# Output projection and first layer norm of a decoder layer: slabs, banks and the order of small work rearranged

## What was changed

The second slab of E2 (33) is split into the scratch and into unused columns of `x_high`, and not into the second slot of `w_high` and `w_low`; the squares keep four blocks for that, and not eight. Its high part is copied earlier. The query slabs 36 and 37 lie in crossed slots; slab 38 gets the high part from ScalarE and the low part from VectorE, in the buffer of the output slabs. In the last chunk E2 takes turns in four banks (2, 5, 0, 3) and not in two. The statistics of the second chunk come two blocks later. The low parts of the group norm (`gn_low`) are made one by one between the joins, and were made in fours.

```diff
@@ -68,6 +68,9 @@
 SUMMED = (0, 7, 14, 20)
+E2_LAST = ((2, "E2L"), (0, "E2M"))
+
+
 def times(n, banks):
     return {b: n * k for b, k in banks.items()}
...
@@ -112,7 +115,7 @@
           ("PM", {b: 3 for b in POOL_BANKS}, ()), ("E1", SIX, (5,)), ("GM", {6: 1}, ()),
           ("M0", ONE_EACH[0], ()), ("M1", ONE_EACH[1], ()), ("M2", ONE_EACH[2], ()), ("E1B", SIX, (5,)), ("GV", {6: 1}, ()),
           ("R0", ONE_EACH[3], ()), ("E1C", SIX, (5,)), ("R1", ONE_EACH[4], ()), ("E1D", SIX, (5,)), ("R2", ONE_EACH[5], ()),
-          ("E2", *HALVES), ("C1", LN_MEAN, ()), ("T1", SIX, ()),
+          ("E2", *HALVES), ("E2L", {2: 2, 5: 2}, (5,)), ("C1", LN_MEAN, ()), ("T1", SIX, ()), ("E2M", {0: 2, 3: 2}, (3,)),
           ("XQ", *LINEAR), ("ATT", {6: 6, 7: 5, 0: 5, 1: 8, 4: 8, 2: 8, 5: 8}, ()), ("DS", {DSCORE: 1}, (DSCORE,)),
           ("C2", {6: 1, 7: 1}, ()), ("DEC", {DTURNED: 1, DPICK: 1, 6: 2, 7: 2}, tuple(range(8))),
           ("XO0", {0: 1, 1: 1, 3: 1, 4: 1}, (1, 4)), ("XO1", {0: 3, 1: 3, 3: 3, 4: 3}, ()), ("XO2", {6: 4, 7: 4}, (6, 7)),
...
@@ -194,6 +197,8 @@
     out_high = at("w_out_high", [P, 2, SLAB], f32r, O_Q + CB * BLK * 4)
     out_low = at("w_out_low", [P, 2, SLAB], f32r, O_Q + CB * BLK * 4 + 2 * SLAB * 4)
     squares = at("squares", [P, NB, T], f32, O_XH)
+    turn1_high = at("w_turn1_high", [P, SLAB], f32r, O_S + 3 * T * 4)
+    turn1_low = xh[:, 4:8, CHUNKS[2][0]:CHUNKS[2][0] + 256]
     first_round = at("first_round", [P, T], f32r, O_S + 2 * T * 4)
     minus128 = at("minus_128", [P, P], f32r, O_PAR)
     late_high = at("w_late_high", [P, 6, SLAB], f32r, O_XH + 4 * T * 4)
...
@@ -724,10 +729,16 @@
         def out_split_low(n):
-            slot, (high, low) = n % 2, (wh, wl) if n < S_E2 + 2 else (out_high, out_low)
+            slot = n % 2
             pool.wait_ge(sem("out_w_high"), n - S_E2)
             pool.sem_inc(high_done, 1)
-            pool.tensor_tensor(low[:, slot, :], raw[:, slot, :], high[:, slot, :].bitcast(f32), ALU.subtract).then_inc(split_done, 1)
+            if n == S_E2 + 1:
+                pool.wait_ge(sem("x_restored"), NB)
+                pool.tensor_tensor(turn1_low, raw[:, slot, :].rearrange("p (a n) -> p a n", a=4),
+                                   turn1_high[:].bitcast(f32).rearrange("p (a n) -> p a n", a=4), ALU.subtract).then_inc(split_done, 1)
+            else:
+                pool.tensor_tensor(out_low[:, slot, :], raw[:, slot, :], out_high[:, slot, :].bitcast(f32), ALU.subtract)\
+                    .then_inc(split_done, 1)
         def squares_added(c, lo, hi):
...
@@ -749,19 +760,24 @@
         for n in range(S_E2 + 1, S_E2 + 4):
             out_split_low(n)
         squares_added(0, 1, NB)
+        split(S_XQ, 0, S_XQ // 2, MEM_SLABS, freed=S_E2, at=1)
         squares_added(1, 1, NB)
         ln_low(1, 0, 0, 4)
         squares_added(2, 1, 3)
-        split(36, 0, 18, MEM_SLABS, freed=S_E2 + 1)
+        ln_low(1, 0, 4)
         squares_added(2, 3, 5)
-        ln_low(1, 0, 4)
-        squares_added(2, 5, 7)
         pool.wait_ge(sem("out_w_high"), 4)
         pool.sem_inc(high_done, 1)
-        pool.tensor_tensor(wl[:, 1, :], raw[:, 1, :], wh[:, 1, :].bitcast(f32), ALU.subtract).then_inc(split_done, 1)
+        pool.tensor_tensor(wl[:, 0, :], raw[:, 1, :], wh[:, 0, :].bitcast(f32), ALU.subtract).then_inc(split_done, 1)
+        squares_added(2, 5, 7)
         ln_low(1, 1)
         ln_low(1, 2)
-        splits(38, 44)
+        pool.wait_ge(split_done, S_XQ + 3)
+        pool.sem_inc(high_done, 1)
+        split(S_XQ + 3, 1, S_XQ // 2 + 1, MEM_SLABS, at=0)
+        with pool.Fori(S_XQ // 2 + 2, S_XQ // 2 + 4) as i:
+            for p in range(2):
+                split(2 * i + p, p, i, MEM_SLABS, at=1 - p)
         for c, (a, z) in enumerate(CHUNKS):
             if c < 2:
                 pool.wait_ge(full[3 + c], FILLED["XQ"][3 + c] + 4)
...
@@ -1001,21 +1019,31 @@
                     elif n == 3:
                         last.then_inc(full[b], 1)
-        def half_chunk(stage, p, turn, k0, m, c, ready=None, slots=(wh, wl), pivoted=False):
+        def turn1_block(m, k):
+
+            i = m * 4 + k
+            return turn1_high[:, i * P:(i + 1) * P], turn1_low[:, i // 2, (i % 2) * P:(i % 2 + 1) * P]
+
+        def half_chunk(stage, p, turn, k0, m, c, ready=None, slots=(wh, wl), pivoted=False, block_of=None):
             a, z = CHUNKS[c]
             b = 3 * m + c
-            take(b, FREED[stage][b] + turn)
+            if stage == "E2" and c == 2:
+                b, stage = E2_LAST[turn % 2]
+                b += 3 * m
+                take(b, FREED[stage][b] + turn // 2)
+            else:
+                take(b, FREED[stage][b] + turn)
             for k in range(4):
                 if ready:
                     pe.wait_ge(sem("mix_low"), ready + k)
                 w = slice((m * 4 + k) * P, (m * 4 + k + 1) * P)
-                last = product(ps[b][:, 0:z - a], slots[0][:, p, w], slots[1][:, p, w], *q_parts(k0 + k, a, z), k == 0,
-                               k == 3 and not pivoted)
+                high, low = block_of(m, k) if block_of else (slots[0][:, p, w], slots[1][:, p, w])
+                last = product(ps[b][:, 0:z - a], high, low, *q_parts(k0 + k, a, z), k == 0, k == 3 and not pivoted)
             if pivoted:
                 pe.wait_ge(sem("first_round"), c + 1)
                 last = pe.matmul(ps[b][:, 0:z - a], minus128[:], first_round[:, a:z], start=False, stop=True)
-            last.then_inc(used if b == 5 else full[b], 1)
+            last.then_inc(used if m == 1 and c == 2 else full[b], 1)
         def half_slab(stage, n, p, turn, k0, blocks=(0, 1), ready=None):
...
@@ -1116,12 +1144,12 @@
             if turn == 0 and m == 1:
                 pe.wait_ge(sem("minus_set"), 1)
             half_chunk("E2", turn % 2, turn, 0, m, c, PB + CB * c + 1 if turn == m == 0 else None,
-                       (wh, wl) if turn < 2 else (out_high, out_low), turn + m > 0)
+                       (wh, wl) if turn < 2 else (out_high, out_low), turn + m > 0, turn1_block if turn == 1 else None)
             if turn == 0 and m == 1:
                 b = 6 + c % 2
                 take(b, FREED["C1"][b] + c // 2)
                 pe.matmul(ps[b][:, 0:z - a], minus128[:], first_round[:, a:z], start=True, stop=True).then_inc(full[b], 1)
-            if c and turn == 1 and m == 0:
+            if c and turn == c and m == 0:
                 ln_stats(1, c - 1)
         for c in range(3):
...
@@ -1137,8 +1165,11 @@
                 pe.wait_ge(sem("x_norm_low"), NB * (3 * (n - 1) + c) + k + 1)
             return ready
-        pair_by_chunks("XQ", S_XQ, x_normed(1), after=last_stats(1))
-        pairs("XQ", S_XQ, 1, 3, x_parts)
+        pair_by_chunks("XQ", S_XQ, x_normed(1), after=last_stats(1), crossed=True)
+        slab("XQ", S_XQ + 2, 0, 1, x_parts, slots=(out_high, out_low), slot=0)
+        slab("XQ", S_XQ + 3, 1, 1, x_parts, slot=0)
+        for p in range(2):
+            slab("XQ", S_XQ + 4 + p, p, 2, x_parts, slot=1 - p)
         def scores(t):
...
@@ -1689,18 +1720,23 @@
                     act.wait_ge(sem("gn_out"), CB * c + i)
                     act.copy(q[:, i - 1, 0, a:z], qf[:, i - 1, T + a:T + z]).then_inc(sem("mix_high"), 1)
+        def out_high_half(n):
+
+            slot = n % 2
+            act.wait_ge(sem(f"raw_in{slot}"), 16 * (n // 2 + 1 - MEM_SLABS // 4))
+            if n == S_E2 + 1:
+                act.wait_ge(split_done, S_E1)
+                high = turn1_high[:]
+            else:
+                act.wait_ge(used, {S_E2 + 2: S_E2, S_E2 + 3: S_E2, S_XQ + 1: S_E2 + 1, S_XQ + 2: S_E2 + 3}[n])
+                high = wh[:, 0, :] if n == S_XQ + 1 else out_high[:, slot, :]
+            act.copy(high, raw[:, slot, :]).then_inc(sem("out_w_high"), 1)
+
         gn_outputs(0)
+        out_high_half(S_E2 + 1)
         gn_outputs(1)
-
-        def out_high_half(n):
-
-            slot, high = n % 2, out_high if S_E2 + 2 <= n < S_XQ else wh
-            act.wait_ge(sem(f"raw_in{slot}"), 16 * (n // 2 + 1 - MEM_SLABS // 4))
-            act.wait_ge(used, S_E2 if n < S_XQ else S_E2 + 2)
-            act.copy(high[:, slot, :], raw[:, slot, :]).then_inc(sem("out_w_high"), 1)
-
-        out_high_half(S_E2 + 1)
         out_high_half(S_E2 + 2)
+        out_high_half(S_E2 + 3)
         def ln_1():
...
@@ -1708,22 +1744,22 @@
                 a, z = CHUNKS[c]
                 if c == 0:
                     act.wait_ge(sem("kv_low"), 2)
-                act.wait_ge(free[c], FREED["E2"][c] + 1)
+                act.wait_ge(free[c], FREED["E2L" if c == 2 else "E2"][c] + 1)
                 act.copy(first_round[:, a:z], xf[:, 0, a:z]).then_inc(sem("first_round"), 1)
             def square(c, lo, hi):
                 a, z = CHUNKS[c]
                 for j in range(lo, hi):
                     act.wait_ge(sem("row_joined"), NB * c + j + 1)
-                    act.activation(squares[:, j, a:z] if j else s[:, 1, a:z], xf[:, j, a:z], ACT.Square)\
```

(90 more changed lines are left out.)

## The computation

```python
def decoder_layer(x, conv_ctx, pool_ctx, mem_k, mem_v, pos0, ...):
    h = x @ w_in + b_in
    a, g, p = jnp.split(h, [D_CONV, 2 * D_CONV], axis=-1)
    u = a * jax.nn.sigmoid(g)
    o_conv, conv_new = conv_branch(u, ...)      # causal conv of 31 taps, group norm per token, silu
    o_pool, pool_new = pool_branch(p, ...)      # trailing means of 2/4/8/16 minus token, a map per group
    mix = jnp.concatenate([o_conv, o_pool], axis=-1) @ w_out
    x = layer_norm(DN_ALPHA * x + mix, ln1_g, ln1_b)
    x = layer_norm(DN_ALPHA * x + cross_attn(x, mem_k, mem_v, xq_w, xo_w), ln2_g, ln2_b)
    f = jnp.square(jax.nn.relu(x @ w1 + b1)) @ w2 + b2
    x = layer_norm(DN_ALPHA * x + f, ln3_g, ln3_b)
```

## Baseline

| | before |
|---|---|
| median of 3 runs | 1328.41 us (1328.33 to 1329.57) |
| profiled execution, its own time | 1329.45 us |
| its span | 1327.4 us |
| TensorE busy | 1276.9 us, 96% |
| VectorE busy | 892.4 us, 67% |
| GpSimd busy | 805.4 us, 61% |
| ScalarE busy | 550.8 us, 41% |

### Its profile

How to read it: one execution, slowest core, us unless ns; L and a number is a source line. 1 busy time by engine, 2 the same in 40 slices (tenths; PEclk the granted TensorE clock), 3 DMA queues, 4 the chain that set the end, 5 groups by cost and what they waited for, 6 DMA issues and landing times.

```text
span 1327.4 us, 22618 instructions
## 1 busy us (share of the span) xinstructions
PE 1276.9 (96%) x8960; PEld 1229.3 (93%) x8960; DVE 892.4 (67%) x1079; ACT 550.8 (41%) x1014; POOL 805.4 (61%) x612
## 2 busy tenths in 40 slices
PE   7999999998999999999999999999999999999995
PEld 7999978888899978989989999999999999989995
DVE  4899995677313853387964354434688899896767
ACT  5333444445412531145645554554644344422223
POOL 0796989656732823729363544545679999984522
PEclk9999999999999999999999999999999999999998
DMA  8222452010110375201232322324443322355012
GB/s 273 66 52 41 130 174 80 33 48 17 48 47 17 128 257 188 79 16 33 98 146 97 114 98 97 129 96 148 146 162 114 114 79 84 130 198 192 32 49 83
DMA packets 59037, 137.20 MB, mean 103 GB/s; under 512 B 21568, under 2 KB 27968, under 8 KB 56512
## 3 DMA queue, kind: packets, MB, share of 16 engines
q1 hardware_dynamic: 49184, 133.00, 28.8%
q10 hardware_dynamic: 9760, 2.93, 0.9%
HBM read 107.03 MB, written 28.88 MB: 102 GB/s over the span
## 4 chain that ended last, share of the span: by engine, by line
PE 55%; DVE 32%; issue 4%; POOL 4%; ACT 3%; DMA 2%; SPq 0%; DVEq 0%; ACTq 0%; POOLq 0%
PE bank L893 17%; PE bank L894 17%; PE bank L895 17%; DVE bank L2147 11%; DVE form_low L2634 3%; DVE ffn_sum L2666 2%; DVE weight_sums L2650 2%; POOL x_low L746 1%; DVE product_sums L2666 1%; DMA form_full<-hidden 1%; ACT x_full L1770 1%; DVE bank L2287 1%; DVE form_full L2628 1%; DVE w_raw L2650 1%; ACT x_high L1774 1%
## 5 line engine op out<-in xcount | busy, mean ns | idle before, releaser
L893 PE MATMUL bank<-x_high,w_high 128*128 128x384 f32 (+2 forms) x912 | 286.7, 314 | 14.9 <-DVE x_low L2134 7.7
L894 PE MATMUL bank<-x_low,w_high 128*128 128x384 f32 (+2 forms) x912 | 284.3, 312 | 0.0
L895 PE MATMUL bank<-x_high,w_low 128*128 128x384 f32 (+2 forms) x912 | 284.1, 312 | 0.0
L893 PE MATMUL bank<-form_high,w_high 128*128 128x264 f32 x672 | 192.3, 286 | 5.7 <-DVE ffn_sum L2666 3.4
L894 PE MATMUL bank<-form_low,w_high 128*128 128x264 f32 x672 | 191.5, 285 | 0.0
L895 PE MATMUL bank<-form_high,w_low 128*128 128x264 f32 x672 | 190.5, 283 | 0.0
L893 PEld LDWEIGHTS bank<-x_high,w_high 128*128 128x128 f32 x912 | 172.2, 189 | 17.9 <-DVE w_low L2127 7.6
L894 PEld LDWEIGHTS bank<-x_low,w_high 128*128 128x128 f32 x912 | 172.5, 189 | 0.0
L895 PEld LDWEIGHTS bank<-x_high,w_low 128*128 128x128 f32 x912 | 172.4, 189 | 0.0
L2147 DVE SCALAR_TENSOR_TENSOR bank<-mix_full,params,bank 128x1024 f32<-128x1024 f32 x109 | 140.6, 1290 | 4.2 <-DVE mix L2179 0.5
L893 PEld LDWEIGHTS bank<-form_high,w_high 128*128 128x128 f32 x672 | 126.3, 188 | 7.5 <-POOL w_low L840 3.3
(11 more groups left out here) (320 smaller groups left out, 3418.7 us busy)
## 6 DMA issues: line engine op xcount, KB each, us to landing
w_raw<-slabs_in SPq DMA_DIRECT2D x110, 512.0 KB, 3.5
dec_kv<-dec_kv_in SPq DMA_DIRECT2D x16, 1024.0 KB, 5.0
hidden<-relu SPq DMA_DIRECT2D x24, 528.0 KB, 2.6
form_full<-hidden SPq DMA_DIRECT2D x24, 528.0 KB, 6.2
mix<-hidden SPq DMA_DIRECT2D x16, 528.0 KB, 5.7
hidden<-relu_low SPq DMA_DIRECT2D x8, 528.0 KB, 2.7
scratch<-slabs_in SPq DMA_DIRECT2D x8, 512.0 KB, 4.3
yT_res<-ffn_sum SPq DMA_DIRECT2D x4, 768.0 KB, 3.5
```

The costliest lines, as they stand in the source:

```text
L893: pe.matmul(out, w_high, x_high, start=first, stop=False)
L894: pe.matmul(out, w_high, x_low, start=False, stop=False)
L895: return pe.matmul(out, w_low, x_high, start=False, stop=last)
```

## Expected

TensorE was taken to bound the kernel, idle from 260 to 360 us only for waits on other engines. Gains of 9.4 us less 1.6 us coming back took 7.8 us off 1328.4: 1320.6 us, range 1316.8 to 1325.8.

## On the chip

Change in run time: -0.43%.

The changed kernel takes 1324.09 us (median of 11 runs, 1322.71 to 1328.24), where the kernel before took 1329.35 us beside it (11 runs, 1327.19 to 1332.08): a ratio of 0.9957, interval 0.9947 to 0.9968, some 5 us faster. On another occasion the same kernel gave 0.9958, 0.9942 to 0.9973. Forecast were 1320.6 us, 1316.8 to 1325.8.

The account below looks back on a forecast made before the run.

Parts of the forecast that it names:

- a wait removed in this stage reaches the end: From 260 to 360 us TensorE idles only for other engines, then runs at 96%; a removed wait should reach the end.
- the single low parts save 3.1 us: Low parts put singly between joins fill VectorE's idle stretches of 280 to 290 us, removing TensorE's 1.91 and 1.24 us waits.
- the later statistics save 2.5 us: Second chunk's statistics, two blocks later with the last square ahead of four affines, lose their 2.47 us wait.
- the slow clock 1.3 us: Behind the last square's wait the clock was 0.83 over 10 us; following blocks took about 1.3 us longer, an estimate.
- the new slots for the weight slabs save 1.06 and 1.46 us: Query slabs: slots free earlier, third slab split by ScalarE and VectorE; 1.06 and 1.46 us of waiting for GpSimd go.
- the 1.6 us taken off for what comes back: Last chunk's normalization must keep up with TensorE 8 us ahead, VectorE nearly full from 300 to 313 us: 1.6 us lost.
- a bank that the first chunk's scaling frees: Last chunk's second block now needs this bank; named among what comes back, with no size of its own.
- move along with TensorE, 8 us ahead: Last chunk's normalization chain starts from the last joined block, so it was to come earlier with TensorE, 8 us ahead.
- The forecast of 7.8 us: Net gain over the whole kernel: 9.4 us of removed waiting and slow clock, less 1.6 us, off 1328.4 us.
- the five waits named: TensorE's waits of 1.91 and 1.24 us for banks, 2.47 us for the last square, 1.06 and 1.46 us for low parts.

## Looking back

### Why the prediction was right, and where it was not

**The main cause.** The kernel is 5 us faster (0.9957, 0.9947 to 0.9968) because small work on VectorE and ScalarE was put in another order, and TensorE's statistics two blocks later. TensorE then no longer waited 1.91 and 1.24 us for banks that VectorE was to free, nor 2.47 us for the last square of the second chunk. With the group norm's low parts one by one and the second chunk's statistics two blocks later, and the slabs and banks left as they were, the kernel took 1323.80 us, 0.9956 of before, against 1324.09 us for the whole change. The first part alone gave 0.9984; with the first part taken out of the whole change the time was 1327.36 us, with the second taken out 1328.72 us.

**That a wait removed in this stage reaches the end: right.** The stretch from the group norm's scale rows to the first transposes fell from 188.3 to 182.1 us, and the time by 4.2 to 7.0 us by its interval.

**That the single low parts save 3.1 us: right in kind.** Both bank waits (1.91 and 1.24 us) went. Alone they brought 2.4 us, since the lead ran into the statistics' wait, which grew by 0.2 us with a slower clock behind it (0.50 over 5 us, where it had been 0.66). The batches were long in part because GpSimd subtracted beside them: four low parts of 128x288 took 3.75 us beside a subtraction of GpSimd, and 2.38 us in the kernel with the batches back, where GpSimd had done it earlier. There only the wait of 1.91 us came back and that of 1.24 us did not.

**That the later statistics save 2.5 us and the slow clock 1.3 us: right.** The wait for the last square (2.47 us) went; the clock was 1.00 and not 0.83 over 10 us, 1.7 us. Put back alone, this part cost 2.8 us of the stretch.

**That the new slots for the weight slabs save 1.06 and 1.46 us: these waits went, but the part as a whole did not bring it.** With slabs and banks included the stretch is 1.0 us shorter, and the time the same within the intervals.

**The step that failed is the 1.6 us taken off for what comes back.** The prediction took this off since TensorE, coming earlier, would meet other waits. They measured 4.48 us. 0.67 us is the wait for a bank that the first chunk's scaling frees, which the prediction had named, though it is the last chunk's fourth block that needs it and not the second. The other three it had not. 0.68 us comes at the end of the first half: GpSimd's subtraction of slab 33 was moved to 255.24 us and runs 2.80 us, and VectorE's low part beside it takes 2.27 us, where it takes 0.55 us without it. 2.17 us comes ahead of the first query slab: the four banks put the last chunk's seventh block into bank 0, which that slab needs, and VectorE joins it only behind a reciprocal of 2.56 us. 0.96 us is waiting for the last chunk's low parts. The prediction looked at the chain that makes them (VectorE's normalization, ScalarE's affines and high parts, GpSimd's low parts) and took it to move along with TensorE, 8 us ahead; they began 5.0 us earlier (337.71 against 342.74 us). The joins, adds, reciprocal and scaling of VectorE filled 13.0 of the 14.1 us from 313.4 to 327.5 us. Behind them ScalarE did the second chunk's affines and high parts until 331.3 us, and only then its share of the last chunk's statistics, for which VectorE sat idle for 4.26 us:

```profile
331.75 0.47 DVE L2312 TENSOR_TENSOR bank<-bank,scratch 128x288 f32<-128x288 f32 x1 [4.26 <-ACT scratch L1792]
```

With the join ahead of the reciprocal the 2.17 us were gone, but the low parts began at the same moment, waiting for them grew from 0.96 to 1.84 us, and TensorE was past its last wait for them at 99.2 us of the stretch, as without this edit. Then the clock fell to 0.67 over 5 us; the kernel took 1325.64 us, no better. So up to there the gap before the query slabs did not set the time, and the normalization's chain did.

The balance: 9.29 us of waiting before less 4.85 us after are 4.4 us, and about 1.7 us of clock make 6.1; measured were 6.2 in the stretch and about 5.3 (1329.35 less 1324.09) in the time. The forecast of 7.8 us erred by what comes back, 2.9 us too little. The gains came out a little above the forecast, about 10.6 against 9.4 us: the five waits named were 8.1 us as expected, small ones that the prediction had not counted were 0.8 us, and the clock gave 1.7 and not 1.3. Why the time fell by 0.9 us less than the stretch no run shows; its interval, 4.2 to 7.0 us, holds both.

### What to carry to other kernels

Before a batch of small subtractions goes into a queue ahead of work that frees a bank, put them singly into the gaps behind it; and put the one short instruction that a statistic waits for ahead of the long run that does not feed it. When waits are added up for a forecast, ask for each what TensorE meets when it comes that much earlier: here half of the 9.3 us came back as other waits, mostly because the chain that feeds the next products could not come earlier by as much. A wait that the trace puts down to nothing may be a bank held by a join in a full queue; moving that join tells, and tells too whether the wait was worth anything.

### What the runs showed of the hardware that was not expected

VectorE's subtraction of two SBUF operands (128x384) takes 0.55 us by itself. Beside a GpSimd subtraction that began at 255.24 us and ended at 258.04 us it started at 256.18 us and ended at 258.45 us, 0.41 us behind GpSimd's end. The low part before it, begun at 255.25 us, took 0.55 us; and GpSimd's subtraction, which took 2.42 us in the kernel with the low parts in fours, took 2.80 us here. So each seems to have held up the other in turn. The Trainium skill, "SBUF — State Buffer", section "Who interferes with whom", says of such a pair: "A DVE instruction with two SBUF inputs contends with a GpSimd instruction that reads SBUF"; it calls the contention an exclusive lock, in which the order of issue decides who blocks. The trace agrees, with 2.27 against 0.55 us. Four such low parts in a row took 7.97 us with GpSimd's subtractions of two slabs beside them, and 5.78 us with the first of them alone.

The cost of a wait to TensorE's clock was not fixed. A gap of 2.17 us ahead of the query slabs left the granted clock at 1.00 in the changed kernel; with the low parts in fours one of 2.17 us at the same place stood beside a clock of 0.83 over 320 to 330 us. Three short waits of 1.84 us together, with small gaps between, were followed by 0.67 over 5 us, where a single one of 0.96 us was not.

The same instructions, far behind the changed code, took 245.6 us in one execution of the changed kernel and 243.6 us in another; the one had a wait of 1.9 us for ScalarE that the other had not. A lead of some 2 us is read more surely from a stretch with fixed ends than from one profile's span.
